# GpSimd computes the low part of each V tile in a mixture-of-experts stage, in place of VectorE

## What was changed

`split_v`, the subtraction that gives the low part of a V tile, moves from VectorE's program to GpSimd's, with the same waits. GpSimd issues the first 8 gathers, and then in every step a quarter of the step's gathers, the step's low parts, and the rest of the gathers. Counts of gathers per step, buffers and sizes stay as they were.

```diff
--- before.py
+++ after.py
@@ -1717,7 +1717,7 @@
 
         @block.gpsimd
         def _(pool):
-            for i in range(GATHERS):
+            def gather(i):
                 gb, k = divmod(i, 2 * SLOTS)
                 r = i % RING
                 if i >= RING:
@@ -1726,6 +1726,30 @@
                 pool.indirect_dma_start(ring[:, r, :], None, table,
                                         bass.IndirectOffsetOnAxis(experts[:, gb, k % SLOTS:k % SLOTS + 1], 0)
                                         ).then_inc(landed[r], 16)
+
+            def split_v(n):
+                g, q = divmod(n, GS)
+                pool.wait_ge(v_hi, n + 1)
+                if g:
+                    pool.wait_ge(v_ps, NR * g)
+                pool.tensor_tensor(vlo[:, q, :], vf[:, n % 2, :], vhi[:, q, :].bitcast(F32), ALU.subtract
+                                   ).then_inc(v_lo, 1)
+
+            for i in range(RING):
+                gather(i)
+            done = RING
+            for n in range(NK):
+                upto = min(GATHERS, RING + gone_by[n])
+                half = done + (upto - done) // 4
+                for i in range(done, half):
+                    gather(i)
+                for d in VPREP[n % GS]:
+                    if n + d >= 0:
+                        split_v(n + d)
+                for i in range(half, upto):
+                    gather(i)
+                done = upto
+            split_v(NK - 1)
 
         @block.tensor
         def _(pe):
@@ -1861,14 +1885,6 @@
                 dve.tensor_tensor(ulo[:, n % 2, :, :], ub[:, n % 2, :, :], uhi[:, n % 2, :, :].bitcast(F32), ALU.subtract
                                   ).then_inc(u_lo, 1)
 
-            def split_v(n):
-                g, q = divmod(n, GS)
-                dve.wait_ge(v_hi, n + 1)
-                if g:
-                    dve.wait_ge(v_ps, NR * g)
-                dve.tensor_tensor(vlo[:, q, :], vf[:, n % 2, :], vhi[:, q, :].bitcast(F32), ALU.subtract
-                                  ).then_inc(v_lo, 1)
-
             def multiply(n, c):
                 cols = slice(c * HT, (c + 1) * HT)
                 dve.wait_ge(wt_in[n % 2], 16 * (n // 2 + 1))
@@ -1909,9 +1925,6 @@
                 part(2)
                 if n + 1 < NK:
                     split_u(n + 1)
-                for d in VPREP[s]:
-                    if n + d >= 0:
-                        split_v(n + d)
                 part(4)
                 multiply(n, 0)
                 part(6)
@@ -1926,7 +1939,6 @@
                 part(10)
                 if taken:
                     take(g - 1, 3 * s + 2)
-            split_v(NK - 1)
             gathers(GATHERS)
             for u in range(NR):
                 take(GROUPS - 1, u)
```

## The program it belongs to

```python
eidx = jnp.take_along_axis(cidx, ti, axis=-1)           # 8 heads x 16 experts per token
g = jax.nn.softmax(tv, axis=-1)
u = jnp.take(expert_u, eidx, axis=0)
act = jax.nn.gelu(jnp.einsum("phkd,pd->phk", u, xt), approximate=False)
vv = jnp.take(expert_v, eidx, axis=0)
return jnp.einsum("phk,phkd->pd", g * act, vv)
```

## Where the time went without the edit

| | before |
|---|---|
| time, median of 3 runs | 3458.6 us (3457.3 to 3458.83) |
| the profiled execution's span | 3463.2 us |
| TensorE (PE) busy | 3083.7 us, 89% |
| VectorE (DVE) busy | 2933.5 us, 85% |
| ScalarE (ACT) busy | 1039.1 us, 30% |
| GpSimd (POOL) busy | 1870.8 us, 54% |
| transfers, mean over the span | 254 GB/s |

### Profiler output for the unedited kernel

One profiled execution on the slowest core, in us unless ns is written; L12 is line 12 of the kernel. 1 busy time (PEld: TensorE's weight loads), 2 busy tenths in 40 slices (PEclk: granted clock), 3 DMA queues, 4 the chain that ended last, 5 costly groups with the idle time before them and its releaser, 6 DMA issues. The chain is left out here.

```text
span 3463.2 us, 48933 instructions
## 1 busy us (share of the span) xinstructions
PE 3083.7 (89%) x17637; PEld 2704.9 (78%) x17637; DVE 2933.5 (85%) x6501; ACT 1039.1 (30%) x2134; POOL 1870.8 (54%) x1733
## 2 busy tenths in 40 slices
PE   8999999888889898379999999999999999999991
PEld 5478888755889898379888888888888888898880
DVE  5555567657499999799999999999999999999977
ACT  2122222131177777522222222222222212222210
POOL 0000000000099999677777777777777677777740
PEclk8999999989999999689999999999999999999995
DMA  5332231273324434699999999999999999999964
GB/s 210 126 49 50 50 89 51 66 264 114 122 58 104 92 74 98 169 361 385 390 373 374 378 386 396 378 374 364 393 392 393 372 372 372 396 388 384 368 245 158
DMA packets 430620, 881.21 MB, mean 254 GB/s; under 512 B 196214, under 2 KB 218102, under 8 KB 428970
## 3 DMA queue, kind: packets, MB, share of 16 engines
q0 software_dynamic: 153264, 555.98, 42.0%
q1 hardware_dynamic: 277114, 322.10, 29.0%
HBM read 810.17 MB, written 67.80 MB: 254 GB/s over the span
## 5 line engine op out<-in xcount | busy, mean ns | idle before, releaser
L1726 POOL DMA_INDIRECT arena<-in_expert_u,experts x512 | 704.7, 1376 | 252.2 <-issue 128.3
L1726 POOL DMA_INDIRECT arena<-in_expert_v,experts x512 | 686.8, 1341 | 266.3 <-DVE arena L1855 134.9
L1855 DVE SCALAR_TENSOR_TENSOR arena<-arena,wgt 128x1024 f32<-128x1024 f32 x508 | 650.8, 1281 | 26.9 <-DMA arena<-in_expert_v,experts 3.2
L1846 DVE CUSTOM_DVE_ANT_1 arena<-arena,h2T 128x1024 f32<-128x1024 f32 x512 | 608.7, 1217 | 23.9 <-DMA arena<-in_expert_u,experts 23.1
L1479 POOL TENSOR_SCALAR hotJ<-cst,pickT 128x128 f32<-128x128 f32 x640 | 441.6, 707 | 126.3 <-ACT pickT L1452 94.6
L1742 PE MATMUL a<-h2T_hi,uhi 128*128 128x320 f32 x2048 | 345.5, 311 | 56.6 <-DVE ulo L1861 56.5
L1764 PE MATMUL v<-vhi,whi 128*128 128x512 f32 x768 | 307.3, 400 | 74.7 <-DVE vlo L1869 69.3
L1742 PEld LDWEIGHTS a<-h2T_hi,uhi 128*128 128x128 f32 x2048 | 315.6, 189 | 63.2 <-DVE ulo L1861 58.3
L1742 PE MATMUL a<-h2T_lo,uhi 128*128 128x320 f32 x2048 | 344.5, 311 | 0.0
L1742 PE MATMUL a<-h2T_hi,ulo 128*128 128x320 f32 x2048 | 342.7, 309 | 0.0
L1742 PEld LDWEIGHTS a<-h2T_lo,uhi 128*128 128x128 f32 x2048 | 313.6, 189 | 0.0
(11 more groups left out here) (315 smaller groups left out, 5980.0 us busy)
## 6 DMA issues: line engine op xcount, KB each, us to landing
ub<-in_expert_uT SPq DMA_DIRECT2D x128, 512.0 KB, 7.1
arena<-in_expert_v SPq DMA_DIRECT2D x128, 512.0 KB, 8.1
weight_d<-arena SPq DMA_DIRECT2D x10, 4096.0 KB, 20.9
arena<-weight_d SPq DMA_DIRECT2D x128, 320.0 KB, 6.4
wa<-in_w_ada SPq DMA_DIRECT2D x8, 2048.0 KB
W<-in_w_heads SPq DMA_DIRECT2D x8, 2048.0 KB, 15.2
wa_o<-in_w_ada SPq DMA_DIRECT2D x4, 2048.0 KB
wq<-in_w_pq SPq DMA_DIRECT2D x4, 2048.0 KB, 19.7
```

Of the source, the lines that this page charges most:

```text
L1726: pool.indirect_dma_start(ring[:, r, :], None, table, bass.IndirectOffsetOnAxis(experts[:, gb, k % SLOTS:k % SLOTS + 1], 0)).then_inc(land ...
L1846: dve.tensor_tensor_reduce(u, u, h2, 1.0, 0.0, ALU.mult, ALU.add, dots[:, k:k + 1]).then_inc(used, 1)
L1855: dve.scalar_tensor_tensor(dst, src, wk, dst, ALU.mult, ALU.add).then_inc(used, 1)
```

## Timing with the edit

Run time went up by 8.7%.

The changed kernel took 3760.0 us, against 3458.0 us before (four runs each): a ratio of 1.0871, 95% interval 1.0856 to 1.0885, some 302 us slower.

What follows compares the result with a forecast made beforehand. VectorE was taken as fullest (484.88 us busy of 500), beside nearly full TensorE and transfers. Terms of 100 us (GpSimd's room) and a conditional 154 us (holding) were not summed explicitly; it expected some +75 us: 3535 us, range 3410 to 3630.

Steps and rivals of the forecast that it cites:

- The side: Whole kernel after the change: slower, at a chance of 0.65, against 0.29 for faster and 0.06 for the same.
- the holding: Expert stage: if VectorE is held while GpSimd reads two operands, it loses 2.4 us per 1.2 us shed, 154 us.
- the missing room: GpSimd in the expert stage: 128 subtractions cost 345 us, 100 us more than its free time of 245 us.
- its two terms: Expert stage: VectorE held during GpSimd's reads, 154 us, and GpSimd's work beyond its free time, 100 us.
- The price of a subtraction: On GpSimd: two to three memsets of 953 ns, 1.9 to 2.9 us, say 2.4 us, plus 0.3 us of issue.
- late gathers: GpSimd's order: subtractions stand before gathers, so a late gather stops VectorE, which waited only 24.7 us for landings before.
- TensorE's 62.5 us of waits: Expert stage: TensorE's waits for vlo, 62.5 us, were said to hang on VectorE.
- The way to the faster side: Expert stage: gathers shorten, the subtraction hides, VectorE's 153 us come off until others bind; some 50 us, 3405 us; faster 0.29.

## Looking back

### Why the prediction was wrong

**The side was right, the size was not.** The prediction said 3535 us, some 75 us slower; measured were 3760.0 us, 302 us slower. The main cause is that GpSimd, while it subtracts two operands in SBUF, holds those instructions of VectorE that read two operands there too: they stand until it is done. In the changed kernel VectorE's own instructions grew by 301 us in sum, 2.35 us for each of the 128 subtractions, about the 2.43 us that one takes on GpSimd; it had shed 153 us. Nearly all of the growth lies in 97 instructions, each of which overlaps a subtraction. With constants written in place of the subtraction, same places and signals, all of them were back at their old lengths, and the kernel took 3653.6 us. With subtractions on GpSimd that nobody used, beside VectorE's own, the kernel took 3774.6 us (one run); with writes in their place 3533.5 us.

**The term that was mis-sized.** The prediction had the holding as an "if", at a net 128 x 1.2 = 154 us; in VectorE's busy time the groups give 301 less 153 = 148 us, so the price was right. It then counted only "some +75 us" of it and of the missing room together, a mean over doubt given as the likeliest case: its two terms alone, 154 and 100 us, add up to more than the 172 us that the top of its range allowed. The price of a subtraction, 2.4 us, was a choice from the middle of 1.9 to 2.9 us, estimated from a memset of 953 ns; it came out right (2.35 us at least, 2.43 in the median), with some luck.

A multiply of 0.48 us lasted 5.34 us beside two subtractions of 4.79 us together, and beside 2560 columns of memsets a tile it took 0.49 us on average. The Trainium skill, "SBUF — State Buffer", Who interferes with whom, has it that a VectorE instruction with two SBUF inputs contends with a GpSimd instruction that reads SBUF, not with one that only writes it; in this the trace agrees. The Trainium skill, "SBUF — State Buffer", Summary: rules for kernel authors, adds that of the two the second one to issue is blocked until the first finishes; the recorded starts do not bear this out, since 50 of the 97 held instructions of VectorE begin 0.13 to 0.60 us ahead of the subtraction that they overlap, and are held all the same.

**The step that was missing.** The prediction feared late gathers; what came late in the changed kernel were the low parts. It took TensorE's 62.5 us of waits for them as something that would go with VectorE's load, and put nothing for them. In GpSimd's order the fourth tile of each group stands behind six gathers, and the waits became 258 us between 1500 and 3500 us, each 7 to 10 us long and followed by matmuls of 512 columns that took 0.63 us in place of 0.39 (the granted clock was 0.50 where it was read). With that subtraction moved ahead of the six gathers and nothing else changed, the kernel took 3681.7 us (one run), 78 us less, and the waits were 26 us. With the reads gone first, the same move was worth 149 us (3653.6 to 3504.3 us). The reads are worth 106 us in the order of the change and 177 us in the mended one. Mended together they gave back 256 of the 302 us, more than the 78 and 106 us that each gave back alone: while one is left, it hides a part of what the other costs. That TensorE's waits for low parts are what hides VectorE's lateness is argued, not shown.

**GpSimd's room.** That 345 us of work would not fit into 245 us of free time failed as a sum: in the changed kernel GpSimd still waited 266 us for VectorE, which had become slower itself. (The 245 us were also those of 1500 to 3300 us alone; by the rows of the groups, 85.5, 22.1, 134.9 and 22.8, the whole stage had 265 us.) What was true in it is the delay of gathers: writes of about the same length, put between the gathers of the kernel before and used by nobody, cost 76 us, with 98 us of waits for landings where there were 26. GpSimd's time is also the third and smallest cause in the changed kernel: with reads and order both mended it took 3504.3 us (a ratio of 1.0142), and with GpSimd's writing cut to 16 columns a tile besides 3468.6 us (1.0011). That it acts through late gathers there is not shown: the waits for landings fell only from 108 to 87 us.

**The way to the faster side** was priced at 50 us for VectorE's relief. With the low parts only signalled, 16 columns written a tile and in the mended order, the kernel took 1.0011 (0.9998 to 1.0023) of the time before, with VectorE at 446 us of 500 in a stretch where it was at 485. TensorE stood at 478 us (479 before) and the transfers at a share of 0.99 (1.00). So in that order VectorE's 153 us were worth nothing. That it was the fullest of three that were all full is the likely reason, argued from these shares; that GpSimd's 178 us of waits for high parts, ahead of its gathers, ate up the gain is the rival, which no run excludes.

### What to carry to other kernels

Before an elementwise operation goes to GpSimd, count which of its operands are read from SBUF and what VectorE reads meanwhile: in this kernel two busy engines with two SBUF operands each took turns, so that work that is twice as long on GpSimd made VectorE slower, not freer. Look at what else is full beside the engine that is relieved: with VectorE at 97% beside TensorE's 96% and the transfers' 100% nothing was won in the order that was measured. And where a producer moves into another engine's program, its place in that order counts as much as its length: six gathers ahead of the last of four tiles cost 78 us here, and 149 us once the reads were gone.

### What the runs showed of the hardware

While it is held, VectorE's instruction counts as busy, so that its share of 91% in the stage was in part standing; only the mean length of its groups gives it away. Which instructions are held depends on which meet GpSimd's: in the changed kernel mostly the multiplies (485 to 1208 ns), with subtractions of half the length `wlo` (818 to 1340 ns on average) and the dot products (1217 to 1365 ns). GpSimd's subtraction varies too, from 2.35 to 3.39 us, and 46 of the 128 took over 2.5 us. Whether a subtraction also holds instructions of VectorE with one operand in SBUF is not shown: none of the 186 sums taken over from PSUM met one. With constants written in place of the subtraction none of VectorE's instructions grew by 0.2 us, though some 350 of those with two SBUF operands overlapped a write. Writes are not free of it altogether: in the run with extra writes, three of the four products that begin a weighted sum, a row times a scalar (0.75 us elsewhere), met two memsets each and lasted 1.14 us, and the second memset 1.17 us in place of 0.75. And a wait of TensorE costs more than its length: after 8.9 us the granted clock was 0.50, and matmuls of 512 columns that took 0.39 us took 0.63.
